# An expert stage with block transposes on VectorE, permuted weight rows and two load queues

**Trace summary.** One profiled execution on the slowest core, in us unless ns is written; L12 is line 12 of the kernel. 1 busy time (PEld: TensorE's weight loads), 2 busy tenths in 40 slices (PEclk: granted clock), 3 DMA queues, 4 the chain that ended last, 5 costly groups with the idle time before them and its releaser, 6 DMA issues.

```text
span 1536.0 us, 43559 instructions
## 1 busy us (share of the span) xinstructions
PE 1498.5 (98%) x20646; PEld 1084.5 (71%) x20646; DVE 405.8 (26%) x434; ACT 359.0 (23%) x416; POOL 84.7 (6%) x114
## 2 busy tenths in 40 slices
PE   7999899999999989999999999999999999999997
PEld 6999789999889988665665665665655655555654
DVE  4565754543546573000000000000000000000013
ACT  4656543443465652000000000000000000000001
POOL 2010310000101030200000000000000000000100
PEclk9999999999999999999999999999999999999999
DMA  9763376564656337999999999999999999999992
GB/s 331 235 218 126 112 225 227 166 202 158 223 181 216 131 117 299 382 401 362 383 402 400 371 402 407 379 395 408 371 394 408 373 395 407 373 396 408 395 391 111
DMA packets 175987, 471.56 MB, mean 307 GB/s; under 512 B 9038, under 2 KB 64998, under 8 KB 175809
## 3 DMA queue, kind: packets, MB, share of 16 engines
q1 hardware_dynamic: 170352, 449.45, 78.5%
q0 software_dynamic: 5456, 19.34, 3.9%
HBM read 459.99 MB, written 9.04 MB: 305 GB/s over the span
## 4 chain that ended last, share of the span: by engine, by line
PE 93%; DVE 2%; DMA 2%; POOL 1%; ACT 1%; issue 1%; SPq 0%; DVEq 0%; POOLq 0%
PE psum L1693 32%; PE psum L1758 18%; PE psum L283 10%; PE psum L285 10%; PE psum L284 10%; PE psum L1710 5%; DMA deep<-in_moe_w_gate 1%; PE psum L1736 1%; POOL gates L544 1%; PE psum L1427 0%; DMA gain<-in_norm_g 0%; PE psum L1675 0%; PE psum L1787 0%; SPq L394 0%; PE psum L1476 0%
## 5 line engine op out<-in xcount | busy, mean ns | idle before, releaser
L1693 PE MATMUL psum<-deep,sel 128*32 128x256 f32 x6144 | 345.5, 381 | 2.6 <-DMA deep<-in_moe_w_gate 2.6
L1693 PEld LDWEIGHTS psum<-deep,sel 128*32 128x32 f32 x6144 | 197.9, 110 | 136.2 <-issue 4.5
L283 PE MATMUL psum<-xT_hi,w_hi 128*128 128x256 f32 (+1 forms) x800 | 227.6, 285 | 7.7 <-DVE xT_lo L921 7.7
L273 DVE TENSOR_TENSOR w_lo<-raw,w_hi 128x2048 fp32r<-128x2048 f32 (+3 forms) x88 | 197.8, 2253 | 109.4 <-ACT w_hi L266 109.2
L284 PE MATMUL psum<-xT_lo,w_hi 128*128 128x256 f32 (+1 forms) x800 | 225.2, 282 | 0.0
L285 PE MATMUL psum<-xT_hi,w_lo 128*128 128x256 f32 (+1 forms) x800 | 225.2, 282 | 0.0
L266 ACT ACTIVATE w_hi<-raw 128x2048 fp32r<-128x2048 f32 (+3 forms) x88 | 163.5, 1861 | 76.0 <-PE psum L285 64.5
L1693 PE MATMUL psum<-raw,sel 128*32 128x256 f32 x3072 | 174.6, 379 | 1.1 <-DVE sel L1191 1.1
L1758 PE MATMUL psum<-raw,eT 128*32 128x256 f32 x3072 | 168.7, 379 | 0.0
L283 PEld LDWEIGHTS psum<-xT_hi,w_hi 128*128 128x128 f32 (+1 forms) x800 | 151.7, 190 | 9.7 <-DVE xT_lo L921 8.4
L847 ACT ACTIVATE e_silu<-psum 128x768 f32<-128x768 f32 x24 | 19.5, 811 | 585.9 <-PE psum L1693 585.9
(11 more groups left out here) (292 smaller groups left out, 1230.0 us busy)
## 6 DMA issues: line engine op xcount, KB each, us to landing
deep<-in_moe_w_up SPq DMA_DIRECT2D x80, 1024.0 KB, 18.6
deep<-in_moe_w_gate SPq DMA_DIRECT2D x64, 1024.0 KB, 16.8
raw<-in_moe_w_down SPq DMA_DIRECT2D x64, 1024.0 KB, 18.3
raw<-in_moe_w_gate SPq DMA_DIRECT2D x48, 1024.0 KB, 18.5
deep<-in_moe_w_down SPq DMA_DIRECT2D x48, 1024.0 KB, 15.3
raw<-in_w_in SPq DMA_DIRECT2D x36, 1024.0 KB, 6.5
raw<-in_moe_w_up SPq DMA_DIRECT2D x32, 1024.0 KB, 18.1
raw<-in_ffn_w_gate SPq DMA_DIRECT2D x10, 1024.0 KB, 5.4
```

The costliest lines, as they stand in the source:

```text
L273: nc.vector.tensor_tensor(w_lo[0:parts, u % SPLIT, 0:n], raw[0:parts, u % RAW, 0:n], w_hi[0:parts, u % SPLIT, 0:n].bitcast(F32), ALU.subtr ...
L283: nc.tensor.matmul(o, lhs[0], rhs[0], start=start, stop=False)
L1693: last = M.matmul(flat[LANES * t:LANES * t + LANES, bank + 256 * r:bank + 256 * r + 256], sel[:, kk, LANES * g:LANES * g + LANES], w[:, c, ...
```

**Timings so far.**

| what | value |
|---|---|
| time, median of 3 (us) | 1538.62 (1537.07 to 1538.92) |
| profiled execution (us) | 1537.77, span 1536.0, granted clock 0.991 |
| TensorE matmul busy | 1498.5 us, 98% |
| VectorE / ScalarE busy | 405.8 us / 359.0 us |
| DMA over the whole span | 471.56 MB, mean 307 GB/s |
| sync engine's queue | 449.45 MB, 78.5% of 16 engines |
| a unit, issue to landing | 15.3 to 18.6 us (median by tile) |

**Reference program.**

```python
D_MODEL, SEQ, N_EXPERTS, TOP_K, D_FF_EXPERT = 1024, 256, 8, 2, 3584

def moe_swiglu(h, router_w, w_gate, w_up, w_down):
    ...
    logits = (h @ router_w).astype(jnp.float32)
    top_val, top_idx = lax.top_k(logits, TOP_K)
    wts = jax.nn.softmax(top_val, axis=-1)
    gate = jnp.sum(jax.nn.one_hot(top_idx, N_EXPERTS, dtype=jnp.float32) * wts[..., None], axis=-2)

    def run(args):
        xc, gc = args
        a = jnp.einsum('nd,edf->nef', xc, w_gate)
        u = jnp.einsum('nd,edf->nef', xc, w_up)
        hid = jax.nn.silu(a) * u * gc[..., None].astype(xc.dtype)
        return jnp.einsum('nef,efd->nd', hid, w_down)
    ...
```

**Modification.** The rows of the weights are assigned to partitions in another order: of gate and up, partition p holds rows 8p to 8p+7 in place of p, p+128 and so on; of down, rows 8p to 8p+7 of its 1024 (4p to 4p+3 in the last step). The same permutation comes out of 32x32 block transposes on VectorE, which now make eT from e_hid and sel from x_rows. TensorE's `turn` and `rows_T` and ScalarE's copies are gone. A column tile t now always holds block t of 256 columns, and each group g has its own bank. The loops of `project` and `down` run over the units outermost, so a unit is released when its own products are done. Odd units are issued by ScalarE, just ahead of its silu where both wait for the same unit; even ones, and the first 14, stay on the sync engine. y_e is stored in 4 transfers in place of 12, x_rows is loaded in 4 of 1 KB rows in place of one of 4 KB rows. The placing of the last expert's rows and its scatter follow the new layout.

```diff
         down_end = (20, 32, 42)
+
+        def unit_source(e, k):
+
+            eg, eu = (w[0, bass.ds(e, 1)].rearrange("a (p k) n -> p (a k) n", k=KC) for w in (moe_w_gate, moe_w_up))
+            for at, j in ((16, 0), (28, 1), (36, 2), (40, 3)):
+                chunks = KC if j < STEPS - 1 else KC // 2
+                if at <= k < at + chunks // 2:
+                    ed = moe_w_down[0, bass.ds(e, 1), WIDE * j:WIDE * j + chunks * P, :].rearrange("a (p m) n -> p (a m) n", m=chunks)
+                    return ed[:, 2 * (k - at):2 * (k - at) + 2, :]
+            if k >= 32:
+                hf, n = divmod(k - 32, 2)
+                return (eg, eu)[n][:, 4 * hf:4 * hf + 4, WIDE * (STEPS - 1):D_E]
+            for w, starts in ((eg, (0, 8, 20)), (eu, (4, 12, 24))):
+                for j, at in enumerate(starts):
+                    if at <= k < at + 4:
+                        return w[:, 2 * (k - at):2 * (k - at) + 2, WIDE * j:WIDE * j + WIDE]
+
+        def load_ring(queue, k, src, i, half):
+
+            first = isinstance(i, int) and i == 0
+            if not first or half or k >= RING:
+                queue.wait_ge(ring_used, i * PER_EXPERT + (MOE_UNITS * half + k - RING + 1))
+            elif k < RAW:
+                queue.wait_ge(lo_ready, MOE_U + k - RAW + 1)
+            else:
+                queue.wait_ge(unit_used, MOE_U - SPLIT + min((k - RAW) // 2 + 1, SPLIT))
+            queue.dma_start(ring(k).rearrange("p (a b) -> p a b", a=src.shape[1]), src).then_inc(ring_landed[k % RING], 16)
...
+                for k in range(PER_EXPERT):
+                    if k % 2 == 0 or (first and k < RING):
+                        load_ring(sp, k, unit_source(i, k), i, half)
+                    if k == 18 and not first:
+                        store_y(i - 1, half)
+                    if k == 20 and not last:
+                        sp.wait_ge(x_stored, 64 * (half + 1))
+                        sp.wait_ge(sel_ready, i + (EXPERTS * half + 1))
+                        for t in range(4):
+                            sp.dma_start(x_rows[LANES * t:LANES * t + LANES, :, :],
+                                         x_sent[bass.ds(i * CAPACITY + CAPACITY, CAPACITY), LANE_COLS * t:LANE_COLS * t + LANE_COLS]
+                                         .rearrange("(g s) c -> s g c", g=GROUPS)).then_inc(x_rows_landed, 16)
 
...
+                    for k in range(RING + 1, PER_EXPERT + (0 if last else RING), 2):
+                        if k < PER_EXPERT:
+                            load_ring(act, k, unit_source(i, k), i, half)
+                        else:
+                            load_ring(act, k - PER_EXPERT, unit_source(i + 1, k - PER_EXPERT), i + 1, half)
+                        if k - RING + 1 in gate_end:
+                            silu(i, gate_end.index(k - RING + 1))
+                    if last:
+                        silu(i, STEPS - 1)
                 each_expert(act, half, expert)
...
                                   psum[:, 6:8, 0:4 * CAPACITY]).then_inc(sel_ready, 1)
+
+                def rows_turned(i):
+
+                    dve.wait_ge(x_rows_landed, i * 64 + 64 * ((EXPERTS - 1) * half + 1))
+                    V.transpose(sel[:, :, :].rearrange("p k (g s) -> p g k s", g=GROUPS),
+                                x_rows[:, :, :].rearrange("p g (a k) -> p g k a", k=KC)).then_inc(sel_ready, 1)
 
...
+                        dve.wait_ge(eT_ready, i * STEPS + n)
                     if j < STEPS - 1:
-                        V.tensor_tensor(e_hid[:, :], e_silu[:, :], flat[:, UP:UP + GROUPS * 256], ALU.mult).then_inc(e_hid_ready, 1)
+                        V.tensor_tensor(e_hid[:, :, :], e_silu[:, :, :], psum[:, UP:UP + GROUPS, 0:256], ALU.mult).then_inc(e_hid_ready, 1)
+                        dve.wait_ge(e_hid_ready, i * STEPS + (n + 2))
+                        V.transpose(eT[:, j, :, :, :], e_hid[:, :, :].rearrange("p g (a m) -> p g m a", m=KC)).then_inc(eT_ready, 1)
                     else:
-                        V.tensor_tensor(e_hid[:, 0:256], e_silu[:, 0:256], flat[:, UP:UP + 256], ALU.mult)
-                        V.tensor_tensor(e_hid[64:128, 256:512], e_silu[64:128, 256:512], flat[64:128, GATE + 512:GATE + 768], ALU.mult).then_inc(e_hid_ready, 1)
+                        V.tensor_tensor(e_hid[64:128, :, :], e_silu[64:128, :, :], psum[64:128, GATE:GATE + GROUPS, 0:256], ALU.mult).then_inc(e_hid_ready, 1)
+                        dve.wait_ge(e_hid_ready, i * STEPS + (n + 2))
+                        for b in range(2):
+                            last = V.transpose(eT[64 * b:64 * b + 64, j, :, 0:KC // 2, :],
+                                               e_hid[64:128, :, P * b:P * b + P].rearrange("p g (a m) -> p g m a", m=KC // 2))
+                        last.then_inc(eT_ready, 1)
...
                 def project(i, k, bank):
 
-                    for r in range(GROUPS):
-                        for hf in range(4):
-                            if r == 0:
-                                landed_at(i, k + hf)
-                            w = ring(k + hf).rearrange("p (a b) -> p a b", a=2)
+                    for hf in range(4):
+                        landed_at(i, k + hf)
+                        w = ring(k + hf).rearrange("p (a b) -> p a b", a=2)
+                        for g in range(GROUPS):
                             for c in range(2):
                                 kk = 2 * hf + c
                                 for t in range(4):
-                                    block, g = (4 * r + t) // GROUPS, (4 * r + t) % GROUPS
-                                    last = M.matmul(flat[LANES * t:LANES * t + LANES, bank + 256 * r:bank + 256 * r + 256],
-                                                    sel[:, kk, LANES * g:LANES * g + LANES], w[:, c, 256 * block:256 * block + 256],
+                                    last = M.matmul(psum[LANES * t:LANES * t + LANES, bank + g, 0:256], sel[:, kk, LANES * g:LANES * g + LANES],
+                                                    w[:, c, 256 * t:256 * t + 256], start=kk == 0, stop=kk == KC - 1)
+                        last.then_inc(ring_used, 1)
...
+                def project_rest(i, k):
+
+                    for hf in range(2):
+                        for n in range(2):
+                            landed_at(i, k + 2 * hf + n)
+                        w = [ring(k + 2 * hf + n).rearrange("p (a h b x) -> p a b h x", a=4, h=2, b=2) for n in range(2)]
+                        for g in range(GROUPS):
+                            for c in range(4):
+                                kk = 4 * hf + c
+                                for t in range(4):
+                                    last = M.matmul(psum[LANES * t:LANES * t + LANES, GATE + g, 0:256].rearrange("p (h x) -> p h x", h=2),
+                                                    sel[:, kk, LANES * g:LANES * g + LANES], w[t // 2][:, c, t % 2, :, :],
                                                     start=kk == 0, stop=kk == KC - 1)
-                            if r == GROUPS - 1:
-                                last.then_inc(ring_used, 1)
...
                     pe.wait_ge(eT_ready, i * STEPS + (s0 + j + 1))
-                    for f in range(6 if j < STEPS - 1 else 2):
...
-                    for hf in range(4 if j < STEPS - 1 else 2):
-                        if r == 0:
-                            landed_at(i, k + hf)
+                    chunks = KC if j < STEPS - 1 else KC // 2
+                    for hf in range(chunks // 2):
+                        landed_at(i, k + hf)
                         w = ring(k + hf).rearrange("p (a b) -> p a b", a=2)
-                        for c in range(2):
-                            cf = 2 * hf + c
-                            block, cc = cf // 2, cf % 2
+                        for g, (bank, at) in enumerate(down_at):
+                            if first and hf == 0 and g == GROUPS - 1:
+                                pe.wait_ge(e_hid_ready, i * STEPS + (s0 + min(j + 3, STEPS)))
+                            for c in range(2):
+                                m = 2 * hf + c
+                                for t in range(4):
+                                    done = M.matmul(psum[LANES * t:LANES * t + LANES, bank, at:at + 256], eT[:, j, g, m, :],
+                                                    w[:, c, 256 * t:256 * t + 256], start=first and m == 0, stop=last and m == chunks - 1)
+                        done.then_inc(ring_used, 1)
```

More of the change, by code:

```diff
@@ L154, in hybrid_trunk @@
             gated = mb("gated", [P, TT, CAPACITY])
-            x_rows = mb("x_rows", [P, D])
+            x_rows = mb("x_rows", [P, GROUPS, LANE_COLS])
             y_back = mb("y_back", [P, TT, 2, D])
             sel = mb("sel", [P, KC, CAPACITY])
[L158 to L161, removed]
+            y_e = mb("y_e", [P, GROUPS, 256])
+            e_silu = mb("e_silu", [P, GROUPS, 256])
+            e_hid = mb("e_hid", [P, GROUPS, 256])
```

(93 more changed lines are left out.)

131 lines of the change are left out of this document (35 added, 96 removed).

**Predicted.** Loading was to become the bound at 110 to 112 us an expert, gaining 12 to 24 us and a few at the end; TensorE alone would give about 1508 us. Likeliest 1513 us, range 1501 to 1530.

**Outcome.** About level: a run takes 0.25% less time than it did.

The changed kernel takes 1533.94 us (1530.17 to 1537.06, 20 runs) against 1537.76 us (1535.39 to 1539.92, 20 runs) for the kernel before: a ratio of 0.9975, with a 95% interval of 0.9967 to 0.9982. It is 4 us faster, where 25 were forecast. Its profiled execution took 1532.09 us, with a span of 1529.9 us against 1536.0.

A forecast was written before the change was run, and what follows sets the result against it.

The forecast's parts named there:

- TensorE's side: Expert stage: the change removes TensorE's transposes and draining, about 40 us; with TensorE alone the kernel takes about 1508 us.
- The wait forecast for a PSUM bank: Third group's down product waits for a bank VectorE still reads: 0.6 us, twice an expert, 10 us in all.
- The block transposes have some ten microseconds of slack each: VectorE in the expert stage: its new block transposes have some ten microseconds of slack each.
- loading becomes the bound: Expert stage: DMA engines are as full as TensorE, so weight loading sets the pace, at 110 to 112 us an expert.
- The bound is 110 to 112 us an expert: Loading in the expert stage: 108.5 us at 406 GB/s plus two to four, less gains of 1.5 to 3 us.
- the slow stretches: Times of low DMA rate, taken as y_e stores in 1 KB rows: lost capacity, adding two to four us an expert.
- rows of 8 KB, earlier release of the units and a second queue: Loading in the expert stage: these, the queue only perhaps, gain 1.5 to 3 us an expert, 12 to 24 us.
- It pays a little for x_rows in pieces of 1 KB: Loading in the expert stage: x_rows in 1 KB pieces costs a little; no separate size given.
- The second queue perhaps fills in beside the stores: Loading of units: a second queue perhaps fills in beside the y_e stores, within the 1.5 to 3 us an expert.
- A few us more at the end: End of the kernel: loading is over soon after 1500 us and TensorE follows more closely, gaining a few us.
- The other side: ScalarE's issues block or units land out of order; TensorE starves some 2 us an expert; about 1550 us; slower 0.08.

**Why the prediction was wrong.**

The forecast was 1513 us, 1501 to 1530; the kernel took 1533.94 us, against 1537.76 us before. The main cause is the loading of weights. At the pace that TensorE reaches without its transposes, the DMA engines have next to no room for anything but weights, and the 0.79 MB an expert of y_e stores and x_rows loads turn into waits of TensorE. With half the weight bytes the changed kernel took 1504.5 us, and with those small transfers cut out it took 1503.1 us: either way about 30 us come back.

- *TensorE's side, an expert from 113.3 to about 109.4 us, 1508 us in all if nothing else bound.* Right, and a little cautious. Two undisturbed experts took 108.78 us each, and the kernel with half the bytes 1504.5 us, with 6 us in it that were lost ahead of the first expert. The wait forecast for a PSUM bank that VectorE still reads, 0.6 us twice an expert, did not show: all steps of an undisturbed expert ran on with 2.59 us a unit, 42 x 2.59 = 108.8 us.
- *The block transposes have some ten microseconds of slack each on VectorE.* Right in kind: 1.62 us each, and done 5 us or more before the down step that reads them.
- *The DMA engines are as full as TensorE, and loading becomes the bound.* The mechanism was right.
- *The bound is 110 to 112 us an expert.* This is the step that failed most: the term was mis-sized. Once the units loaded ahead in the ring of 14 were used up, experts took 113.7, 113.8, 115.8, 111.7 and 114.9 us, 114.0 in the mean, with the half clock in it; that is no better than the 113.33 us of before. The forecast took 108.5 us for the weights and two to four more for the slow stretches, and let rows of 8 KB, earlier release of the units and a second queue take half a microsecond of the sum back. The weights alone did fit: with the small transfers cut every expert took 108.78 us. The slow stretches did not: with those transfers in, it was 5.2 us more. Over the whole kernel they cost 30.8 us, over 4 us an expert, for 1.9 us of bytes: 9.4 us by the stores and 18.3 us by the loads, each cut out alone. What 8 KB rows and earlier release gave was not tested apart.
- *The slow stretches are the y_e stores with their rows of 1 KB.* Misread where they are slowest. In the kernel before, 317 GB/s were moved from 1215 to 1220 us. The sync engine's timeline puts this under the load of x_rows, in rows of 4 KB there, which took 15.5 us to land in the median; the stores took 8.2 us, and 13.1 us at the most:

```profile
1194.49 8.06 SPq L402 DMA_DIRECT2D y_sent<-y_e  x12
...
1205.19 2.01 SPq L431 DMA_DIRECT2D x_rows<-x_sent  x1
```

  The runs agree: from 860 to 1400 us the DMA engines of the changed kernel moved 397 GB/s, 396 with the stores cut and 406 with the loads of x_rows cut. With only the stores cut, experts still took 113.0 us.
- *It pays a little for x_rows in pieces of 1 KB.* Not shown: the loads are dear, but rows of 4 KB, in a transfer of 24 rows, did not help (1536.7 us).
- *The second queue perhaps fills in beside the stores.* Wrong in sign. With all units back on the sync engine the changed kernel took 1527.35 us, 6.6 us less. On two queues the even units, issued by the sync engine, land 26 us after their issue and the odd ones, issued by ScalarE, 12.5 us; TensorE needs them in order, so it waits at an even unit sooner: from the third expert on, and with one queue in earnest only from the fifth. The small transfers on the sync engine's queue are a part of that lag at most: with them cut the two took 21.6 and 16.2 us, and with the loads of x_rows on GpSimd's queue 30.5 and 13.2. The second queue moved no more bytes: 397 GB/s from 860 to 1400 us with two queues and with one. This agrees with the Trainium skill, "DMA: Bandwidth & Descriptors", "Issuing engines are not separate DMA queues", by which both queues run on the same 16 DMA engines and only issue time is saved. By the same page of the Trainium skill, section "Queues, rings and completion order", each DMA engine takes turns between the queues packet by packet. No run here shows that.
- *Nothing was put down for the gather.* Missed: the permuted rows make it read every eighth column of hn as weights, 335 ns a weight load in place of 192. It went from 3.7 to 7.9 us, the granted clock fell to 0.50 for some microseconds behind it, and the first product came 6.0 us later. With neighbouring columns the kernel took 1529.1 us, 4.8 us less.
- *Nothing was put down for the clock.* Missed: after a wait of 3.9 us TensorE was granted 0.51 of its clock and lost some 3 us more. Of the 26.0 us lost from the first expert's first product to the last one's, 17.9 are waits for weights; of the other 8.1, which the lower clock accounts for as far as the windows show, 7.0 fall in the third, fifth and seventh expert.
- *A few us more at the end, since TensorE would follow the last loads closely.* Small: the stretch from the last expert's first product to the end is 1.8 us shorter.
- *The other side: ScalarE's issues block or units land out of order, 1550 us.* Units did land out of step, but the second queue cost 6.6 us and the kernel stayed 16 us below that time.

What stays open is why the loads of x_rows cost 3.2 times their bytes (18.3 us for 2.36 MB), and why the DMA engines move less while these loads are part of the work (397 against 406 GB/s). Its place in HBM is ruled out (1534.8 us when read from the weights instead). Its place on the sync engine's queue is a part (1528.6 us with the loads on GpSimd's queue, 5.3 of 18.3 us). Rows of 4 KB did not help (1536.7 us), in a form whose 24 rows don't divide evenly among the 16 DMA engines.

**What to carry to other kernels.**

When two resources are both at their full share, work taken from one is worth only what the other has in reserve. Measure that reserve before counting the gain: halve the bytes, or cut the side traffic, and see which limit the time falls to. Don't count a small transfer by its bytes on full DMA engines; cut it out and measure. Try it on a queue other than the one that feeds the critical engine (worth 5.3 us here), and if two queues share one stream, check that their units land in step. A permutation that is free for the weights' loads can still be paid for where it is applied to the activations.

**What the runs showed of the hardware.**

- Small transfers of the same 384 KB an expert are not alike on full DMA engines: stores of y_e cost 9.4 us over seven experts, loads of x_rows 18.3 us over six. With the loads in, the engines moved 396 to 397 GB/s, with or without the stores; without the loads 406.
- A weight load of 128x128 in float32 took 335 ns with columns eight apart, 192 ns with neighbouring ones.
- A block transpose of 128x768 in float32 on VectorE, reading e_hid with a stride of eight, took 1.62 us, and one of 64x384 took 0.90 us.
- The DMA share is 1.00 to 1.03 whether 415 or 333 GB/s are moved, so a full share doesn't tell the rate. With half the weight bytes the share was 0.70 at 212 GB/s and a unit landed 4.2 us after its issue; in the changed kernel it was 12.5 and 26.3 us.
